# Expert weights read from memory in another row order, with the token features and sums stored to match

## The diff under test

A load of gate or up still takes 512 rows, but partition p now receives the four neighbouring rows 4p to 4p+3, which is one run of 8 KB in memory, where it received rows p, p+128, p+256 and p+384, four runs of 2 KB. A down unit is now 256 whole rows of 1024 columns (rows 2p and 2p+1 to partition p, one run of 8 KB), where it was all 512 rows and half of the columns. So that products still match, the features in `xh` and `xl`, and the sums in `gs` and `us`, are stored in the permuted order, by copies that read with a stride of four elements (or two) and write densely. The down matmuls of a unit now go over two blocks of features and two halves of the columns, and both units add into both PSUM banks. The number and the sizes of the matmuls, the copies, the loads and the buffers stay as they were.

```diff
+        def interleaved(ap):
+            return ap.rearrange("p t (i q k) -> p (t i) k q", i=2, k=4)
...
             if i < 4:
                 src = (w_gate if i < 2 else w_up)[lay, e, 512 * (i % 2):512 * (i % 2) + 512, :]
             else:
-                src = w_down[lay, e, :, 512 * (i - 4):512 * (i - 4) + 512]
-            return src.rearrange("(k p) n -> p k n", p=P)
+                src = w_down[lay, e, 256 * (i - 4):256 * (i - 4) + 256, :]
+            return src.rearrange("(p k) n -> p (k n)", p=P)
...
-                                sp.dma_start(raw[:, c % RAW], expert_source(i, lay, 2 * it + j)).then_inc(raw_in[c % RAW], 16)
+                                sp.dma_start(raw[:, c % RAW].rearrange("p k n -> p (k n)"), expert_source(i, lay, 2 * it + j)).then_inc(raw_in[c % RAW], 16)
...
-                            passes(pc[:, 2 + i, :], lambda k: hst[:, k, :], c + 4 + i, True, True)
+                            for k in range(2):
+                                for cb in range(2):
+                                    o, a, at_ = pc[:, 2 + cb, :], hst[:, 2 * i + k, :], 2 * k + cb
+                                    mm(o, a, whi[:, (c + 4 + i) % SPLIT, at_, :], start=(i == 0 and k == 0), stop=False,
+                                       skip_group_check=True)
+                                    last = mm(o, a, wlo[:, (c + 4 + i) % SPLIT, at_, :], start=False, stop=(i == 1 and k == 1),
+                                              skip_group_check=True)
+                            last.then_inc(unit_done, 1)
...
-                give(fn(xh[:], x[:], ACT.Copy), "xh_ready")
+                give(fn(xh[:].rearrange("p t (i k q) -> p (t i) k q", i=2, k=4), interleaved(x[:]), ACT.Copy), "xh_ready")
...
-                        A.do(fn(gs[:, :], pc[:, 0, :], ACT.Copy), se["g_copied"], n + 1)
+                        A.do(fn(gs[:].rearrange("p (i k q) -> p i k q", i=2, k=2), pc[:, 0, :].rearrange("p (i q k) -> p i k q", i=2, k=2), ACT.Copy), se["g_copied"], n + 1)
...
-                        A.do(fn(us[:, :], pc[:, 1, :], ACT.Copy), se["u_copied"], n + 1)
+                        A.do(fn(us[:].rearrange("p (i k q) -> p i k q", i=2, k=2), pc[:, 1, :].rearrange("p (i q k) -> p i k q", i=2, k=2), ACT.Copy), se["u_copied"], n + 1)
...
-                V.do(tt(xl[:], x[:], xh[:].bitcast(F32), ALU.subtract))
+                V.do(tt(xl[:].rearrange("p t (i k q) -> p (t i) k q", i=2, k=4), interleaved(x[:]),
+                        xh[:].bitcast(F32).rearrange("p t (i k q) -> p (t i) k q", i=2, k=4), ALU.subtract))
```

## What the kernel has to compute

```python
def _moe(x, router_w, router_b, w_gate, w_up, w_down):
    ...                                   # router: best group of 4 experts, then the best 2 in it
    y = jnp.zeros_like(t)                 # t: 256 tokens x 1024
    for e in range(N_EXPERTS):            # w_gate[e], w_up[e]: 1024 x 512; w_down[e]: 512 x 1024
        h = jax.nn.silu(t @ w_gate[e]) * (t @ w_up[e])
        y = y + combine[:, e:e + 1] * (h @ w_down[e])
    return y.reshape(b, s, d)
```

## The kernel as it stood

| | before |
|---|---|
| median of 3 runs | 1766.18 us (1761.4 to 1766.74) |
| the profiled execution, its own time | 1762.88 us |
| span of its profile | 1761.2 us |
| mean granted TensorE clock | 0.939 |
| PE busy | 1531.1 us, 87% |
| DVE busy | 1196.0 us, 68% |
| ACT busy | 977.1 us, 55% |
| HBM read | 347.01 MB |

### Profiler output for the unedited kernel

One profiled execution on the slowest core, in us unless ns is written; L12 is line 12 of the kernel. 1 busy time (PEld: TensorE's weight loads), 2 busy tenths in 40 slices (PEclk: granted clock), 3 DMA queues, 4 the chain that ended last, 5 costly groups with the idle time before them and its releaser, 6 DMA issues. The chain is left out here.

```text
span 1761.2 us, 22055 instructions
## 1 busy us (share of the span) xinstructions
PE 1531.1 (87%) x7971; PEld 1290.0 (73%) x7971; DVE 1196.0 (68%) x1219; ACT 977.1 (55%) x848; POOL 36.4 (2%) x51
## 2 busy tenths in 40 slices
PE   3998999899986888888769899998999678889885
PEld 3977889798865677776568688897887567777763
DVE  4658765655556878877655677665556668888885
ACT  2573544543535777877536635444535457777763
POOL 2000000000001000000010000000000100000000
PEclk8999999999996999999979899999999879999998
DMA  7544344434434899999565343444444359999992
GB/s 221 156 148 145 109 143 137 145 122 143 151 132 141 301 323 323 340 323 316 184 197 168 118 151 105 141 144 129 144 143 155 122 181 315 338 335 311 322 317 101
DMA packets 175259, 349.66 MB, mean 199 GB/s; under 512 B 7640, under 2 KB 8288, under 8 KB 175136
## 3 DMA queue, kind: packets, MB, share of 16 engines
q1 hardware_dynamic: 172288, 339.03, 57.2%
q0 software_dynamic: 2848, 9.05, 1.9%
HBM read 347.01 MB, written 1.05 MB: 198 GB/s over the span
## 5 line engine op out<-in xcount | busy, mean ns | idle before, releaser
L1314 DVE TENSOR_TENSOR wlo_m<-raw,whi_m 128x2048 fp32r<-128x2048 f32 x128 | 295.6, 2310 | 335.5 <-ACT whi_m L900 330.9
L1719 DVE TENSOR_TENSOR wlo<-raw,whi 128x2048 fp32r<-128x2048 f32 x192 | 434.5, 2290 | 117.4 <-ACT whi L1136 117.0
L900 ACT ACTIVATE whi_m<-raw 128x2048 fp32r<-128x2048 f32 x128 | 244.2, 1911 | 460.1 <-PE pb L483 353.2
L1136 ACT ACTIVATE whi<-raw 128x2048 fp32r<-128x2048 f32 x192 | 363.7, 1910 | 104.2 <-PE pc L760 57.5
L481 PE MATMUL pb<-whi_m,xth 128*128 128x512 f32 x576 | 235.9, 409 | 8.2 <-DVE wlo_m L1314 8.2
L482 PE MATMUL pb<-wlo_m,xth 128*128 128x512 f32 x576 | 229.1, 398 | 0.0
L483 PE MATMUL pb<-whi_m,xtl 128*128 128x512 f32 x576 | 229.0, 398 | 0.0
L759 PE MATMUL pc<-whi,xg 128*128 128x512 f32 x512 | 203.1, 397 | 23.2 <-DVE wlo L1719 20.8
L760 PE MATMUL pc<-wlo,xg 128*128 128x512 f32 x512 | 199.7, 390 | 0.0
L759 PEld LDWEIGHTS pc<-whi,xg 128*128 128x128 f32 x512 | 96.1, 188 | 55.5 <-DVE wlo L1719 33.4
L481 PEld LDWEIGHTS pb<-whi_m,xth 128*128 128x128 f32 x576 | 109.2, 190 | 34.7 <-DVE wlo_m L1314 9.9
(11 more groups left out here) (362 smaller groups left out, 2364.7 us busy)
## 6 DMA issues: line engine op xcount, KB each, us to landing
raw<-in_w_in SPq DMA_DIRECT2D x96, 1024.0 KB, 5.7
raw<-in_moe_w_gate SPq DMA_DIRECT2D x64, 1024.0 KB, 5.6
raw<-in_moe_w_up SPq DMA_DIRECT2D x64, 1024.0 KB, 7.3
raw<-in_moe_w_down SPq DMA_DIRECT2D x64, 1024.0 KB, 7.0
raw<-in_w_branch SPq DMA_DIRECT2D x24, 1024.0 KB, 5.1
raw<-in_w_out SPq DMA_DIRECT2D x8, 1024.0 KB, 5.1
mbias<-in_merge_b POOLq DMA_DIRECT2D x12, 256.0 KB, 3.7
x<-in_x SPq DMA_DIRECT2D x1, 1024.0 KB, 5.8
```

The lines of the kernel that those rows point to most:

```text
L900: A.do(fn(whi_m[:, u % 2], raw[:, u % RAW], ACT.Copy), mix_hi, lay * MIX_UNITS + u + 1)
L1136: A.do(fn(whi[:, c % SPLIT], raw[:, c % RAW], ACT.Copy), split_hi, base + c + 1)
L1314: V.do(tt(wlo_m[:, u % 2], raw[:, u % RAW], whi_m[:, u % 2].bitcast(F32), ALU.subtract), mix_lo, lay * MIX_UNITS + u + 1)
L1719: V.do(tt(wlo[:, c % SPLIT], raw[:, c % RAW], whi[:, c % SPLIT].bitcast(F32), ALU.subtract), split_lo, base + c + 1 + CREDIT)
```

## A guess before measuring

The prediction took late expert-weight transfers, reaching PE through ACT and DVE, to bound the two expert passes. It summed 1766 - 32 (waits removed) + 4 (lower clock) = 1738 us, with a range of 1712 to 1766 us.

## On the chip

Run time went down by 0.64%.

| | before | changed |
|---|---|---|
| median of 20 runs each | 1765.88 us (1759.09 to 1779.33) | 1756.88 us (1743.73 to 1767.66) |
| ratio, 95% interval | | 0.9936 (0.9915 to 0.9957) |
| the profiled execution, its own time | 1762.88 us | 1750.94 us |
| span of its profile | 1761.2 us | 1749.3 us |
| mean granted TensorE clock | 0.939 | 0.943 |

What follows compares the result with a forecast made beforehand.

Steps and rivals of the forecast that it cites:

- What bounds the passes: Two expert passes: late transfers reach PE through ACT's splits and the `us` copy behind them; PE lost 20.4 us there.
- The other half of the path: First expert pass: late transfers also reach PE through DVE, by `wlo`, which follows the same splits; PE lost 9.4 us.
- How much the faster transfers give back: Two expert passes: some 16 us of PE's waits for `us` and `wlo` removed per pass, 32 us in two.
- 385 GB/s: Expert loads after the change: at about this rate an expert's 6.29 MB take 16.3 us instead of 18.6.
- two stretches of 4 us: Evidence for faster transfers: 404 GB/s as x arrives with other loads; 238 at share 0.59, thus 403, storing 4 KB rows.
- the prediction's stretch of 20 us: Expert passes: transfer engines as good as full, a share of 0.99 for 338 GB/s.
- A unit's 3.25 us: First expert pass: ACT split 82 units in 270 us, so about 3.25 us each and 19.5 us per expert.
- Why the transfers get faster: Expert loads: a unit becomes 128 runs of 8 KB where it was 512 of 2 KB, so transfers can go faster.
- The strided copies I count as free: Permuting copies: no added time, since they have the same elements and the same number.
- The clock: TensorE: its clock may be granted lower as PE gets fuller, which takes 4 us off the gain.
- The order of the down matmuls: Down matmuls in the expert passes: their new order moves nothing.

## Afterwards

### Why the prediction was right in its direction and wrong in its size

The main cause of the measured outcome: the loads of the gate and up weights land sooner when each partition takes four neighbouring rows, in one run (5.6 to 5.0 us for gate, 7.3 to 6.7 us for up, from issue to last byte), and this shortens the two expert passes by 21.6 us (620.7 to 599.1 us), while the strided copies that permute the token features cost 8.2 us of it (39.6 to 43.7 us per layer ahead of the first gate matmul). The kernel went from 1765.88 to 1756.88 us, a ratio of 0.9936 (0.9915 to 0.9957); 1738 us were forecast.

- **What bounds the passes: right in its main path.** The prediction said that late transfers reach TensorE through ACT's fixed order, by the copy of the up sums. With only half of each unit loaded, TensorE's wait for that copy fell from 22.4 to 1.3 us in a stretch of 300 us, the passes took 580.5 us, and the kernel 1731.67 us. So late loads cost the passes 40.2 us before the change. The other half of the path was wrong: the wait for the low parts, 10.4 us in the same stretch, was still 9.9 us with the transfers out of the way.
- **How much the faster transfers give back: mis-sized.** The prediction counted 32 us of waits as removed, at a rate of 385 GB/s. TensorE's idle time in the passes fell by 13.9 us, from 77.9 to 64.0 us, and the rate in 600 to 840 us rose from 321 to 334 GB/s, 4%. The 385 GB/s rested on two stretches of 4 us at 404 and, scaled by its share, 403 GB/s, both with rows of 4 KB. The length of the rows was not the reason: in the kernel before, in the middle of a pass and with expert loads in runs of 2 KB, stretches of 4 us also show 397 and 399 GB/s (572 to 576 and 588 to 592 us). So short stretches did not tell what a steady stream of 240 us does. Nor were the transfers as full as the 338 GB/s of the prediction's stretch of 20 us: over the whole first pass they moved 298 GB/s at a share of 0.86. A unit's 3.25 us are 3.29 by its own rows, 270 us for 82 units, which moves nothing.
- **Why the transfers get faster: the reason given was wrong in the main.** The prediction put it on the runs, 128 of 8 KB per megabyte where there were 512 of 2 KB. With the buffers padded so that the same rows arrive in runs of 2 KB again, the passes still took 602.3 us and the ratio was 0.9967 (0.9940 to 0.9993), against 1.0045 (1.0019 to 1.0070) with the old loads. What brings most of the gain is which rows a partition reads, and of gate and up alone: with that part alone the passes took 597.2 us and the kernel 1749.41 us, ratio 0.9928 (0.9896 to 0.9959); with the down part alone they took 615.9 us, ratio 1.0011 (0.9979 to 1.0044). Whether the run length adds something stays open: the padded kernel's gate loads landed after 5.4 us, between the 5.6 us before and the 5.0 us with runs of 8 KB, but its ratio's interval overlaps that of the changed kernel.
- **"The strided copies I count as free": the step that failed.** It holds for the copies that read PSUM with a step of two elements (578 ns for 512 elements before and after). It fails for those that read SBUF with a step of four, 16 bytes: ACT's copy of 2048 elements went from 1.91 to 3.87 us and DVE's subtraction from 2.29 to 3.81 us. Made dense again, they took 1.91 and 2.29 us, and the kernel had a ratio of 0.9872 (0.9832 to 0.9911), though the stage ahead of the first gate matmul still took 41.2 and 41.9 us, as the strided weight loads that replaced them are slower. With the strided copies of the token features but not the down part of the change, this stage took 43.8 us per layer, and with the down part but not these copies 39.6 us. The Trainium skill, "SBUF — State Buffer", section "Door 1: The DMA port swizzle", tells of 16-byte lines in SBUF, where every access that goes to a new line pays; by that, at a step of four floats every element opens a new line, and the trace agrees with its 2.0 us more for 2048 elements. The section also puts how far one can stride for free at "4 fp32"; at a step of exactly 4 the trace shows a price, and the measurement decides. The two instructions are 3.5 us longer per layer and the stage 4.1 us, so nothing in it hid them.
- **The clock: wrong in sign.** The prediction added 4 us for a lower granted clock as TensorE gets fuller. In the passes the mean granted clock rose from 0.95 to 0.97, and TensorE's busy time for the same 2560 matmuls fell by 7.7 us, from 542.8 to 535.1 us. With half of each unit loaded it was 0.99 and 518.4 us. So of the 40.2 us that late loads cost, 24.4 were matmuls at the lower clock and only 15.8 idle time.
- **The order of the down matmuls: right.** With the old loads and all else changed, the passes took 621.2 us, against 620.7 us before the change.

In short, the forecast was -32 us for waits and +4 us for the clock, -28 us in all. The profiled executions show -13.9 us for waits, -7.7 us for the clock and +8.2 us for the strided copies, a term that the prediction put at nothing, and 1.5 us more outside these stretches. That the passes came as near to the forecast as -21.6 us is in part luck: the clock gave a gain that was forecast as a loss.

What stays open is why one placement is faster than another. Two runs of 4 KB per partition, half a unit apart, gave passes of 586.6 us and a ratio of 0.9829 (0.9776 to 0.9882), better than one run of 8 KB, so neither the length nor the solidity of a run is the rule. The Trainium skill, "DMA: Bandwidth & Descriptors", section "Latency and other measured facts", reports copies whose rate falls when the rows of the partitions lie 512 KiB or more apart in memory, and names the memory's channels as an unverified inference. The rows of neighbouring partitions here lie 2 KB apart before the change and 8 KB after it, and no run here shows whether the cause is the same.

### What to carry to other kernels

When a stage is full of transfers, run it once with half the bytes: that gives about what faster transfers can bring (here 40.2 us of 620.7), before anything is laid out anew, and the engine's busy time beside its idle time shows how much of it is the clock. Then try several ways of dealing the same rows to the partitions, for the time depends on it and does not follow the length of the runs (passes of 621.2, 599.1 and 586.6 us for 2, 8 and 4 KB). And where a new layout is paid by a copy that reads SBUF at a step of 16 bytes, price that copy at up to twice its time (1.66 times on DVE, 2.03 times on ACT) if it stands alone on the path.

### What the runs showed of the hardware that was not expected

- The same megabyte, read by the same number of 2 KB runs, arrived faster when each partition took four neighbouring rows: passes of 602.3 us with 2 KB runs so dealt, 621.2 us with the rows dealt in turn, both at 175259 packets. For the down weights, dealt anew in the same way, no gain could be told (ratio 1.0011, 0.9979 to 1.0044).
- Two runs of 4 KB per partition beat one of 8 KB by 12.5 us in the passes, and ACT's wait for the down loads was nearly gone, 0.5 us in 320 us. Up and down units landed after 6.1 and 5.8 us, against 6.7 us each.
- Reading SBUF at a step of 16 bytes cost ACT a factor of 2.03 (1910 to 3869 ns), DVE 1.66 (2293 to 3806 ns, one of its two inputs at that step), and a weight load of TensorE 1.7 (192 to 330 ns); reading PSUM at a step of 8 bytes cost ACT nothing (578 ns).
- The granted clock in the passes was higher where TensorE stood idle less: 0.95 at 77.9 us of idle time in both passes before, 0.97 at 64.0 us in the changed kernel, 0.99 at 62.1 us with half the bytes. It does not follow the idle time alone: with the strided weight loads it was 0.97 at 45.9 us. In the kernel before, TensorE was busy for 2.46 us of 588 to 592 us, and the clock in 592 to 596 us was 0.50, the lower of its two levels (1.2 and 2.4 GHz); but after 1.54 busy us in 708 to 712 us it stayed at 1.00. Waits for loads thus cost more than their own length: for the same matmuls TensorE was busy 24.4 us longer in the two passes before than with half the bytes.
